# Expert rows weighted on the core and added to h in DRAM by an accumulating scatter, with the experts of the four groups in turn

## What was changed

- The result rows of an expert are multiplied by the router's weight of their slot when VectorE takes them out of PSUM. For that, TensorE forms a table with the weight of each slot by sixteen more small products, and it takes the place of the second column of row numbers.
- The scatter adds each row to sum_rows in DRAM, with one row for each token, which SyncE has filled with h before. The first gather waits for these stores.
- The result rows have four buffers instead of two, and the scatter of a step waits for the one four steps before it.
- The experts run in the order group 0 expert 0, group 1 expert 0, group 2 expert 0, group 3 expert 0, group 0 expert 1, and so on. A token's two experts are of one group, so their two additions lie at least four steps apart.
- The tail loads sum_rows alone (4 MB in all), and VectorE's two weighted adds and the share of ScalarE and GpSimd in the scaling are gone. The gain of the final norm is loaded before the experts.

```diff
@@ -74,13 +74,13 @@
...
-    small[:, C_SLOT:C_SLOT + NF] = e * CAP
+    small[:, C_SLOT:C_SLOT + NF] = (e % EPG * NG + e // EPG) * CAP
...
     slots = np.zeros((P, S_N))
     slots[:, S_SLOT:S_SLOT + P] = np.arange(P)
     slots[:, S_ROW] = np.arange(P) + 1
-    slots[:, S_TILE:] = P * np.arange(2 * NT)
+    slots[:, S_TILE:] = P * (np.arange(2 * NT) % NT)
     altrow = (1 - 2 * (np.arange(HALF) % 2))[None]
     mask = np.full((P, 8, KR, KC), BIG)
@@ -108,7 +108,7 @@
...
     slot_dram = nc.dram_tensor("slot_table", (SLOTS, 2), u32).ap()
-    y_dram = nc.dram_tensor("y_rows", (2 * T, D), f32).ap()
+    sum_dram = nc.dram_tensor("sum_rows", (T, D), f32).ap()
 
     w_in = io["w_in"].rearrange("o (k p) n -> p (o k) n", p=P)
@@ -239,21 +239,22 @@
...
-        y_sb = at("y_sb", 187, [P, 2, D])
+        y_sb = at("y_sb", 36, [P, RING, D])
         slot_all = at("slot_all", 195, [P, NF, 2], u32)
...
-        idx_y = at("idx_y", 195.72, [P, 2, 1], u32)
+        idx_y = at("idx_y", 195.9375, [P, RING, 1], u32)
...
-        g_fin = at("g_fin", 132, [P, D])
-        fin = at("fin", 4, [P, 3, D])
+        in_slot_f = at("in_slot_f", 187, [P, 2, NT, P])
+        sel_w = at("sel_w", 148, [P, 2, NT, NF])
+        g_fin = at("g_fin", 60, [P, D])
+        total = at("total", 68, [P, NT, D])
         o_fin = at("o_fin", 148, [P, NT, D])
         junk_f = at("junk_f", 32, [P, D])
@@ -296,18 +297,19 @@
...
-        gu_loaded = [sem(f"gu_loaded{i}") for i in range(RING)]
-        dn_loaded = [sem(f"dn_loaded{i}") for i in range(RING)]
+        gu_loaded, dn_loaded = xw_in[0:RING], xw_in[RING:2 * RING]
+        XW_LOADS = 2
         gu_hi_set, gu_lo_set = sem("gu_hi_set"), sem("gu_lo_set")
...
-        y_out = [sem(f"y_out{i}") for i in range(2)]
+        y_out = [sem(f"y_out{i}") for i in range(RING)]
         xg_tr, xgT_hi_set, xgT_lo_set, gu_done, silu_set, hid_set, hid_tr, hidT_set, dn_done, y_set = (
             sem(n) for n in ("xg_tr", "xgT_hi_set", "xgT_lo_set", "gu_done", "silu_set", "hid_set", "hid_tr",
                              "hidT_set", "dn_done", "y_set"))
-        yp_loaded = x_loaded
-        gfin_in, e_one, e_two, e_sq, e_rs, e_set = (sem(n) for n in ("gfin_in", "e_one", "e_two", "e_sq", "e_rs", "e_set"))
-        e_scaled, e_pool = sem("e_scaled"), sem("e_pool")
+        total_in = x_loaded
+        h_stored, in_slot_f_set, sel_w_set, weights_done, weights_set = (
+            sem(n) for n in ("h_stored", "in_slot_f_set", "sel_w_set", "weights_done", "weights_set"))
+        gfin_in, e_sq, e_mid, e_rs, e_set = (sem(n) for n in ("gfin_in", "e_sq", "e_mid", "e_rs", "e_set"))
         out_stored = sem("out_stored")
 
         block = ctx.enter_context(nc.Block())
@@ -494,6 +487,8 @@
             sp.dma_start(b_r[:, 0:NG], io["b_router_coarse"].partition_broadcast(P).rearrange("p o n -> p (o n)")).then_inc(router_in, 16)
             sp.dma_start(b_r[:, NG:], io["b_router_fine"].partition_broadcast(P).rearrange("p o n -> p (o n)")).then_inc(router_in, 16)
             def store_hn(t):
+                sp.wait_ge(h_set, NT + t + 1)
+                sp.dma_start(sum_rows[:, t, :], h[:, t, :]).then_inc(h_stored, 16)
                 sp.wait_ge(hn_set, t + 1)
                 sp.dma_start(hn_rows[:, t, :], hn[:, t % 2, :]).then_inc(hn_stored[t % 2], 16)
@@ -544,7 +539,10 @@
...
             load_gu(3, 3)
+            sp.wait_ge(h_stored, 16 * NT)
+            sp.dma_start(g_fin[:], io["norm_final"].rearrange("(o n) -> o n", o=1).partition_broadcast(P).rearrange("p o n -> p (o n)")).then_inc(gfin_in, 16)
             sp.wait_ge(idxx_set, 2)
+            sp.wait_ge(in_slot_f_set, 1)
@@ -555,23 +553,22 @@
...
+                    sp.wait_ge(y_set, NF * b)
...
 
-                sp.wait_ge(y_out[0], 16 * NF // 2 * BLOCKS)
-                sp.wait_ge(y_out[1], 16 * NF // 2 * BLOCKS)
+                for i in range(RING):
+                    sp.wait_ge(y_out[i], 16 * USES * BLOCKS)
             with sp.Else():
-                sp.wait_ge(y_out[0], 16 * NF // 2)
-                sp.wait_ge(y_out[1], 16 * NF // 2)
+                for i in range(RING):
+                    sp.wait_ge(y_out[i], 16 * USES)
             for t in range(NT):
-                sp.dma_start(y_pair[:, t, :, :], y_rows[:, t, :, :]).then_inc(yp_loaded[t], 16)
-                if t == 1:
-                    sp.dma_start(g_fin[:], io["norm_final"].rearrange("(o n) -> o n", o=1).partition_broadcast(P).rearrange("p o n -> p (o n)")).then_inc(gfin_in, 16)
+                sp.dma_start(total[:, t, :], sum_rows[:, t, :]).then_inc(total_in[t], 16)
             for t in range(NT):
-                wait_finished(sp, t)
+                sp.wait_ge(e_set, t + 1)
                 sp.dma_start(out_rows[:, t, :], o_fin[:, t, :]).then_inc(out_stored, 16)
             sp.wait_ge(out_stored, 16 * NT)
             for i in range(2):
@@ -759,19 +756,14 @@
             act.activation(c_e[:], c_d[:], ACT.Exp).then_inc(c_exp, 1)
             act.wait_ge(d_sub, 1)
             act.activation(r8[:, 6, :], r8[:, 5, :], ACT.Exp).then_inc(d_exp, 1)
+            act.wait_ge(in_slot_set, 2)
+            act.activation(in_slot_f[:], in_slot[:], ACT.Copy).then_inc(in_slot_f_set, 1)
             all_blocks(act, step)
-            def e_scale(t):
-
-                act.wait_ge(e_rs, t + 1)
-                act.activation(o_fin[:, t, :], fin[:, t % 3, :], ACT.Copy, scale=ss_e[:, t:t + 1]).then_inc(e_scaled, 1)
-
             for t in range(NT):
-                act.wait_ge(e_two, t + 1)
+                act.wait_ge(total_in[t], 32)
                 if t:
                     act.wait_ge(e_sq, t)
-                act.activation(junk_f[:], fin[:, t % 3, :], ACT.Square, accum_out=ss_e[:, t:t + 1]).then_inc(e_sq, 1)
-                if t - 1 in BY_POOL:
-                    e_scale(t - 1)
+                act.activation(junk_f[:], total[:, t, :], ACT.Square, scale=D ** -0.5, accum_out=ss_e[:, t:t + 1]).then_inc(e_sq, 1)
 
 
         @block.vector
@@ -1031,15 +1023,13 @@
...
                                   over_last(r8[:, 10 + c, :], P), ALU.is_equal).then_inc(in_slot_set, 1)
-            row, empty, y_row, wrap = (table[:, i, :] for i in range(4))
+            row, empty, x_row = (table[:, i, :] for i in range(3))
             dve.wait_ge(table_done, 1)
             link(dve.tensor_reduce(row, bank[6][:, 0:2 * NF].rearrange("p (a e) -> p e a", a=2), AX.X, ALU.add))
-            dve.tensor_scalar(wrap, row, T + 0.5, float(-T), ALU.is_gt, ALU.mult)
             link(dve.tensor_scalar(empty, row, 0.0, float(SKIP + 1), ALU.is_equal, ALU.mult))
-            link(dve.scalar_tensor_tensor(y_row, row, -1.0, empty, ALU.add, ALU.add))
-            link(dve.tensor_tensor(wrap, y_row, wrap, ALU.add))
-            dve.tensor_copy(slot_all[:, :, 0], wrap).then_inc(table_set, 1)
-            dve.tensor_copy(slot_all[:, :, 1], y_row).then_inc(table_set, 1)
+            link(dve.scalar_tensor_tensor(x_row, row, -1.0, empty, ALU.add, ALU.add))
+            by_step = slot_all[:].rearrange("p (j g) c -> p g j c", g=NG)
+            dve.tensor_copy(by_step[:, :, :, 0], x_row.rearrange("p (g j) -> p g j", g=NG)).then_inc(table_set, 1)
             link(dve.tensor_reduce(most[:, 0:1], bank[7][:, NT * NF:(NT + 1) * NF], AX.X, ALU.max))
             dve.tensor_copy(most_i[:, 0:1], most[:, 0:1]).then_inc(most_set, 1)
@@ -1050,6 +1040,8 @@
...
             link(dve.tensor_tensor(mix_w[:, 1, :], mix_w[:, 0, :], ex, ALU.mult))
+            for c, one_hot in enumerate((oh1, oh2)):
+                dve.tensor_tensor(sel_w[:, c, :, :], one_hot[:], over_last(mix_w[:, c, :], NF), ALU.mult).then_inc(sel_w_set, 1)
 
@@ -1063,6 +1055,8 @@
...
                 dve.tensor_copy(slot_of[:], slot_f[:]).then_inc(slots_set, 1)
+                for c in range(2):
+                    dve.tensor_copy(slot_val[:].bitcast(f32)[:, :, c, 1], mix_w[:, c, :]).then_inc(slots_set, 1)
 
@@ -1076,12 +1070,13 @@
...
-            def y_rows_out(n2, p2, k2):
+            def y_rows_out(e2, n2, p2, k2):
 
                 dve.wait_ge(dn_done, n2 + 1)
                 ge(dve, y_out[p2], 16 * k2)
-                dve.tensor_copy(y_sb[:, p2, 0:512], bank[5][:, :])
-                dve.tensor_copy(y_sb[:, p2, 512:], bank[6][:, :]).then_inc(y_set, 1)
+                weight = slot_all[:, e2, 1:2].bitcast(f32)
+                dve.tensor_scalar(y_sb[:, p2, 0:512], bank[5][:, :], weight, None, ALU.mult)
+                dve.tensor_scalar(y_sb[:, p2, 512:], bank[6][:, :], weight, None, ALU.mult).then_inc(y_set, 1)
 
             def step(l, e, n, k, p, ring):
@@ -1094,33 +1089,29 @@
...
+                if l == 1 and isinstance(n, int):
+                    dve.wait_ge(weights_done, 1)
+                    dve.tensor_copy(by_step.bitcast(f32)[:, :, :, 1], bank[7][:, 320:320 + NF].rearrange("p (g j) -> p g j", g=NG)).then_inc(weights_set, 1)
+                    dve.wait_ge(weights_set, 1)
                 if l is None or l >= 2:
```

(81 more changed lines are left out.)

## What the kernel has to compute

```python
def hierarchical_moe(x, w_rc, b_rc, w_rf, b_rf, w_gate, w_up, w_down):
    ...
    coarse_p = jax.nn.softmax(coarse, axis=-1)
    g_w, g_idx = lax.top_k(coarse_p, 1)
    ...
    f_val, f_idx = lax.top_k(fine_sel, TOP_K_FINE)
    f_w = jax.nn.softmax(f_val, axis=-1) * g_w
    expert_id = g_idx * EXPERTS_PER_GROUP + f_idx
    ...
    for e in range(N_EXPERTS):
        hdn = jax.nn.silu(xt @ w_gate[e]) * (xt @ w_up[e])
        y = y + combine[:, e:e + 1] * (hdn @ w_down[e]).astype(jnp.float32)

def reference(...):
    h = x + hybrid_mixer(rmsnorm(x, norm_mix), ...)
    h = h + hierarchical_moe(rmsnorm(h, norm_moe), ...)
    return rmsnorm(h, norm_final)
```

## Baseline

| | |
|---|---|
| time, median of 3 runs | 870.03 us (869.31 to 872.16) |
| profiled execution | 870.06 us |
| its span | 868.1 us |
| TensorE busy | 766.0 us (88%) |
| VectorE, ScalarE, GpSimd busy | 475.9, 334.2, 276.5 us |
| chain that ended last | TensorE 82%, DMA 6%, VectorE 5% |
| DMA | 172.88 MB, mean 199 GB/s |
| hardware and software DMA queues | 155.51 MB and 16.80 MB |

### One profiled run, no edit

The page is one execution under the profiler, slowest core; times in us unless marked ns, Lnnn a source line. Parts: engine busy times, 40 slices in busy tenths (PEclk is TensorE's granted clock), DMA queues, the critical chain, the costliest instruction groups (busy, mean ns, idle before and its releaser), DMA issues.

```text
span 868.1 us, 10853 instructions
## 1 busy us (share of the span) xinstructions
PE 766.0 (88%) x3884; PEld 591.9 (68%) x3884; DVE 475.9 (55%) x664; ACT 334.2 (38%) x519; POOL 276.5 (32%) x274
## 2 busy tenths in 40 slices
PE   4999999999799998999993599999999999999500
PEld 3877888997477777888882477777666777666300
DVE  5346222111355665635347567767777777777177
ACT  5520000001256766512122354555554455554032
POOL 0000000000177765321011334544444444443146
PEclk9999999997989999999995699999999999999855
DMA  8812011119810002146319369999999999993195
GB/s 314 305 45 89 1 49 42 56 50 211 145 37 25 27 25 74 57 108 227 125 55 404 116 240 360 369 368 368 367 366 347 357 365 362 354 367 140 48 390 210
DMA packets 47600, 172.88 MB, mean 199 GB/s; under 512 B 11698, under 2 KB 22083, under 8 KB 38980
## 3 DMA queue, kind: packets, MB, share of 16 engines
q1 hardware_dynamic: 38340, 155.51, 49.6%
q0 software_dynamic: 9216, 16.80, 5.4%
HBM read 161.52 MB, written 27.54 MB: 218 GB/s over the span
## 4 chain that ended last, share of the span: by engine, by line
PE 82%; DMA 6%; DVE 5%; issue 2%; SPq 2%; ACT 2%; POOL 1%; POOLq 0%; ACTq 0%; DVEq 0%
PE bank L366 17%; PE bank L368 17%; PE bank L367 17%; PE bank L1508 13%; PE bank L1368 5%; PE bank L1470 3%; PE bank L1351 3%; DMA mask<-c_mask 2%; PE bank L1343 2%; SPq L463 2%; PE bank L1437 1%; DVE fin L1115 1%; DMA y_pair<-y_rows 1%; PE bank L1429 1%; PE bank L1493 1%
## 5 line engine op out<-in xcount | busy, mean ns | idle before, releaser
L1070 DVE TENSOR_TENSOR gu_lo<-gu_raw,gu_hi 128x2048 fp32r<-128x2048 f32 x64 | 146.2, 2287 | 53.3 <-ACT gu_hi L717 53.2
L1155 POOL TENSOR_TENSOR bm<-mask,bias_g 128x384 f32<-128x384 f32 x64 | 57.8, 932 | 214.4 <-DMA mask<-c_mask 200.1
L717 ACT ACTIVATE gu_hi<-gu_raw 128x2048 fp32r<-128x2048 f32 x64 | 122.3, 1914 | 0.0
L366 PE MATMUL bank<-gu_hi,xgT_hi 128*128 128x512 f32 x256 | 116.3, 454 | 4.0 <-DVE xgT_lo L1076 4.0
L1508 PE MATMUL bank<-dn_raw,hidT 128*128 128x512 f32 x256 | 115.2, 593 | 1.3 <-DVE y_sb L1084 1.3
L368 PE MATMUL bank<-gu_hi,xgT_lo 128*128 128x512 f32 x256 | 102.2, 399 | 0.0
L367 PE MATMUL bank<-gu_lo,xgT_hi 128*128 128x512 f32 x256 | 101.7, 397 | 0.0
L1203 POOL TENSOR_TENSOR idx_y<-slot_all,zero_i 128x1 uint32<-128x1 uint32 x32 | 59.2, 1850 | 83.5 <-DVE y_sb L1084 83.5
L1508 PEld LDWEIGHTS bank<-dn_raw,hidT 128*128 128x128 f32 x256 | 46.2, 190 | 47.5 <-issue 47.4
L366 PE MATMUL bank<-xT_hi,w_hi 128*128 128x512 f32 x160 | 63.7, 398 | 11.4 <-DVE w_lo L837 11.4
L366 PEld LDWEIGHTS bank<-gu_hi,xgT_hi 128*128 128x128 f32 x256 | 49.1, 192 | 20.5 <-issue 7.2
(11 more groups left out here) (210 smaller groups left out, 1438.4 us busy)
## 6 DMA issues: line engine op xcount, KB each, us to landing
gu_raw<-w_gu SPq DMA_DIRECT2D x32, 2048.0 KB, 15.0
dn_raw<-w_dn SPq DMA_DIRECT2D x32, 1024.0 KB, 9.5
y_pair<-y_rows SPq DMA_DIRECT2D x8, 1024.0 KB, 13.6
w_raw<-w_in SPq DMA_DIRECT2D x6, 1024.0 KB, 5.7
xT_raw<-xT SPq DMA_DIRECT2D x8, 512.0 KB, 8.5
x_in<-x SPq DMA_DIRECT2D x8, 512.0 KB, 12.4
vk<-v_rows SPq DMA_DIRECT2D x32, 128.0 KB, 4.2
wo_raw<-w_out SPq DMA_DIRECT2D x16, 256.0 KB, 2.8
```

Source lines behind the costliest of these rows:

```text
L366: pe.matmul(dst, hi, rhi, start=first, stop=False)
L717: act.activation(gu_hi[h_at][:, 4 * j:4 * j + 4, :], gu_raw[r][:, 4 * j:4 * j + 4, :], ACT.Copy).then_inc(gu_hi_set, 1)
L1070: dve.tensor_tensor(gu_lo[r][:, 4 * j:4 * j + 4, :], gu_raw[r][:, 4 * j:4 * j + 4, :], gu_hi[h_at][:, 4 * j:4 * j + 4, :].bitcast(f32), AL ...
L1155: pool.tensor_tensor(bm[:, m % 3, :].rearrange("p (r w) -> p r w", w=KC), mask[:, q, :].rearrange("p (r w) -> p r w", w=KC), view, ALU.sub ...
```

## Timing with the edit

The kernel now needs 1.2% more time.

The changed kernel takes 880.93 us, median of 4 runs (877.44 to 883.03), against 869.88 us before on the same chip (median of 4, 869.31 to 872.16): a ratio of 1.0121, 95% interval 1.0088 to 1.0154. It is slower by 1.2%, more than the runs differ among themselves. The profiled execution took 877.44 us, its span is 875.6 us.

What follows compares the result with a forecast made beforehand. TensorE was taken to set the pace among the experts, 10.05 us each, with DMA nearly full. 870 us, less 23 in the tail, plus 3 to 4 for last scatter and start, gave about 851, 8 times in 10 within 845 to 864.

Steps and rivals of the forecast that it cites:

- the tail: After the experts: 39.6 us from last scatter's landing to last multiply become about 17, 23 us less, with 4 MB loaded.
- the last scatter and the start: Kernel's end and start: 2 us for the adding last scatter, 1 to 2 us for h stores and sixteen products.
- order and buffers: Among the experts: the new expert order and the four scatter buffers give nothing or under 1 us.
- the adding among the experts: Among the experts: no cost in the sum, which priced the adding only at the last scatter, 2 us.
- The rival that came true: Among the experts: adding scatter holds DMA engines several times longer, weights late, 11.5 us per expert, near 880 us; slower 0.06.

## Looking back

### Why the prediction was wrong

The forecast was 851 us, within 845 to 864, with a chance of 0.91 for faster. The kernel took 880.93 us against 869.88 us before, 1.2% slower.

**The main cause.** An expert has 128 slots, one for each partition of its tile. Its tokens, 64 on average, fill the first of them, and slots 0 to 63 are served by one half of the 16 DMA engines. The adding scatter lengthens the work of just those engines beyond the 10.05 us that TensorE needs for an expert. The gathers lie on the same half, and the weights, which need all engines, wait for it too. After ten experts at the old pace, twenty take 11.47 us each: 28 us more over the experts, which outweighs the tail's 22.5 us. Two runs show it: with the adding taken out and nothing else changed, the kernel took 849.39 us; with the adding kept and only the slots laid out so that the rows use all engines, it took 850.89 us.

**Right: the tail.** It was said that the 39.6 us from the landing of the last scatter to the last multiply would become about 17, since 4 MB are loaded in place of 8 and the two weighted adds are gone. They became 17.09 us, and in the way that was said: 12.5 us were put down from the first load's start to the last tile and 4 us from there to the last multiply, and they took 13.1 (852.14 to 865.22) and 3.8.

**Right, or near it: the last scatter and the start.** 2 us were put down for a last scatter that reads, adds and writes; it landed after 6.17 us where it had taken 4.00. 1 to 2 us were put down for the stores of h and the sixteen small products before the first expert, most of which would fall into waits. The products took 7.00 us (475.87 to 482.87), and nearly all of it fell into the wait for the first gather, which was issued at 475.25 us and took 6.4 us to land. The first transposes of gathered rows started at 482.69 us where they had started at 484.24 us, so nothing was lost there, and this term came to nothing.

**Right: order and buffers give little.** With the new order and the four buffers for the scatter kept and only the adding taken out, TensorE was busy all 60 us of each window among the experts, as before.

**Wrong: the adding among the experts was counted as nothing.** The sum had the adding once, at the last scatter. It left the 31 others out and gave no reason, although it had read that the DMA engines were nearly full, at a share of 0.94. Two things were missing in that step.

- The size. Adding rows costs engine time that their bytes don't show. From 600 to 700 us, the packets of the software queue took 13.7% of 16 engines with plain scatters (4.93 MB) and 20.8% with adding ones (5.08 MB), about 7 points or half as much again for gathers and scatters together. The 4 KB packet of a row took 0.33 us in place of 0.16.
- The spread. Shares are means over 16 engines. With 64 rows on eight engines, an estimate from these packets is 64 times 0.17 us over 8 engines, or 1.3 us more for each expert on the loaded half; 1.42 us more were measured. With the rows over all 16 engines, 79.4% for the weights and 20.8% for the rows make just 100% by the mean, and there the kernel kept TensorE's full pace.

That nearly all of the added time shows means that the loaded half had almost no room before the change. The kernel before bears this out. Its weights took 80.9% of 16 engines and its rows 13.6%. With all rows on eight engines these would need 80.9% and twice 13.6%, or 108%. TensorE kept its pace, so this estimate is too high by 8 points at least, but there was little to spare, and the share of 0.94 hid it. What room there was in all shows in the kernel before with its rows over all slots: gathers landed after 5.0 us and not 12.2, at 869.24 us, no other time than without.

That the first ten experts were not slowed fits a lead being used up first: the ring of four weight buffers was full when they began (from 500 to 510 us the DMA share is 0.21). No run was made to show it.

**The rival that came true.** The prediction named an adding scatter that holds the DMA engines longer, so that the weights fall behind, each expert takes 11.5 us and the kernel ends near 880 us, and gave slower 0.06. The mechanism and the pace were right. The rival had been thought to need an adding that is several times dearer; twice for each added row, on half of the engines, was enough. That its total came out nearly to the microsecond is luck. Each of 32 experts at 11.5 us in place of 10.05 would add 46 us to the forecast and give 897 us; it ended at 880.93 because only twenty were slow. A look at 2 us windows of the DMA share in the kernel before shows it falling to 0.67 among the experts, and would have raised that chance:

```profile
650.00:652.00 2.00, 2.00 (x8) 1.14 (x7) 0.87 (x3) 1.18 (x1) 0.84 (x1) 1.00 0.67 232
```

**Not the cause: the latency of the gathers.** In the changed kernel the chain of waits runs over gathers of 20 us, and one might want more buffers for them. With four in place of two the kernel took 876.50 us: the chain then ran over weight loads of 27 us. All queues were late because the same engines were full.

### What to carry to other kernels

A DMA share is a mean over 16 engines. Where a gather or scatter moves only the first rows of a tile, look at short windows of the share. Dips to a half while loads are pending mean that the work is uneven and half of the engines has more of it. Whether that half sets the time is another question: with plain scatters the share fell to 0.50 too, and TensorE was busy all the time. Where it does, a permutation of rows over partitions is a remedy that cost nothing here. Before plain writes are turned into adding ones, price the adding as engine time on the engines that hold the rows, not as bytes on the mean. And where several queues all land late together, more buffers for the one on the chain only move the wait to the next.

### What the runs showed of the hardware that was not expected

- An adding scatter costs engine time well beyond its bytes: 20.8% against 13.7% of 16 engines for nearly the same bytes of gathers and scatters together, since the 4 KB packet of an added row took 0.33 us and that of a plain one 0.16. The last scatter of the kernel, with little else under way, took 6.17 us to land with adding in place of 4.00, and 4.71 us with adding and its rows on all engines.
- The engine of a row in an indirect DMA goes by its partition, in blocks: with tokens 32 to 63 of an expert in slots 32 to 63 the kernel took 880.93 us and often had just 8 packets under way at once; with them in slots 64 to 95 it took 851.93 us and never had fewer than 11 (600 to 700 us).
- Sixteen float32 products, each of a 128 by 128 table with 32 columns, ran as 32 matmuls and took 7.00 us. The granted clock from 476 to 482 us is 0.50, the lower level of 1.2 GHz; TensorE had been mostly idle before. These are lines of the changed kernel's timeline, 475 to 484 us:

```profile
475.25 1.31 POOL L1186 DMA_INDIRECT xg<-hn_rows,idx_x  x1 [1.02 <-issue]
...
475.87 7.00 PE L1464 MATMUL bank<-sel_w,in_slot_f 128*128 128x32 f32 x32 [3.09 <-DVE sel_w L1044]
```
